# The feed-forward input product of a two-block network: seven block products per tile in place of eight, on one core

## The chip, the cores and the metric

One Trainium2 chip, of which the program uses one core. A core has a matrix engine (TensorE, PE in the rows), a vector engine (VectorE, DVE), a scalar engine (ScalarE, ACT), a general engine (GpSimd, POOL) and a queue engine that issues transfers (SyncE, SP). Each works through its own instructions in order, and semaphores hold one back for another. The metric is the device time of one execution in microseconds (us), the median of several runs.

## The reference, cut to what matters

The network is an attention layer, a recurrent layer and then a second block whose last part is a gated feed-forward layer. Only that part is touched:

```
n2 = _rmsnorm(h, pre_ffn_gain)                     # 1024 tokens x 1024
gu = jnp.einsum('bsd,df->bsf', n2, w_ffn_in)       # 1024 x 5632: gate half, up half
ff = jax.nn.silu(gu[..., :D_FF]) * gu[..., D_FF:]  # D_FF = 2816
ff = jnp.einsum('bsf,fd->bsd', ff, w_ffn_out)      # back to 1024
h = h + _rmsnorm(ff, post_ffn_gain)
```

All inputs and the output are float32.

## The kernel before, in words

The program is a row of stages; each ends when all its engines have met at a barrier and the stage's semaphores are cleared. A float32 product is made from two rounded parts of each operand, a high part (the rounded copy) and a low part (what is left), as high·high + high·low + low·high: three matmuls for each 128-row slice of the contraction. The high part of a weight tile is a ScalarE copy, the low part a VectorE subtraction (`low`, L54).

The stage before, `project_stage`, leaves the normed tokens turned and split in `xT` (two tiles of 128 x 8 x 1024: high, low) and has the first weight tile loaded (`begun`).

`ffn_in_stage` (L3176, names beginning `ffi`) walks over 22 tiles of 128 gate columns and the 128 up columns that belong to them. For a tile, gate and up (u = 0, 1) are each multiplied with two halves of 512 tokens, over 8 slices and 3 part products: 2 x 2 x 8 x 3 = 96 matmuls of 512 columns (L3223), into four PSUM banks; a second set of four serves the next tile. ScalarE applies silu to the two gate banks (L3247), VectorE multiplies with the up banks into `hT` (L3271), which keeps all 22 tiles x 1024 tokens in SBUF. The next weights are loaded (L3207) when VectorE has split the tile before. TensorE waits for the banks (`done`) and for the low parts (`low_out`).

`ffn_out_stage` (L3278, names beginning `g8`, in the trace `g`) multiplies `hT` with the output weights in two halves of 512 columns. Each half is 22 steps; a step loads 128 weight rows (256 KB), splits `hT`'s slice (ScalarE L3370, VectorE L54) and the weights (L3373, L54) into double buffers, and issues 24 matmuls (L3356). Then come the norm, the residual and the stores. Between stages TensorE runs a few idle products (`run_idle`, L60).

Of the kernel before, what the change touches and what calls it, by code (L numbers as in the profile page):

```python
# [7 lines left out]
F32 = mybir.dt.float32  # L8
F32R = mybir.dt.float32r
# [4 lines left out]
P = 128  # L14
D = 1024
# [3160 lines left out]
def ffn_in_stage(nc, ap, xT, hT, begun, idle=0):  # L3176

    turns = FF // P // 2  # L3180
    wv = ffn_in_weights(ap)
    with Stage(nc, "ffi") as st:
        w = [begun.tile[:, u, :, :] for u in range(2)]
        wh = [st.sb(f"wh{u}", [P, KT, P], F32R) for u in range(2)]
        wl = [st.sb(f"wl{u}", [P, KT, P], F32R) for u in range(2)]
        g = st.sb("g", [P, LAT])
        acc = [[st.ps(f"acc{b}{i}") for i in range(4)] for b in range(2)]
        w_in = begun.landed
        high_out, low_out, summed = ([st.sem(f"{n}{u}") for u in range(2)] for n in ("high_out", "low_out", "summed"))
        silu, done = st.sem("silu"), st.sem("done")  # L3190

        def tiles(eng, tile):

            with eng.Fori(0, turns - 1) as j:
                tile(j * 2, 0, (j, 1))
                tile(j * 2 + 1, 1, (j + 1, 0))
            tile(2 * turns - 2, 0, (turns - 1, 1))
            tile(2 * turns - 1, 1, None)

        with nc.Block() as block:  # L3200
            @block.sync
            def _(sp):
                def tile(t, b, following):
                    if following is not None:
                        for u in range(2):
                            sp.wait_ge(low_out[u], t + 1)
                            sp.dma_start(w[u][:, :, :], wv[following[0], following[1], u]).then_inc(w_in[u], 16)  # L3207

                tiles(sp, tile)

            @block.tensor
            def _(pe):
                pe.sem_inc(done, 2)
                run_idle(pe, acc[0][0][:, :], xT[0][:, 0, 0:P], xT[0][:, 0, 0:512], idle)

                def tile(t, b, following):
                    pe.wait_ge(done, t + 1)
                    for u in range(2):
                        pe.wait_ge(low_out[u], t + 1)
                        for h in range(2):  # L3220
                            for k in range(KT):
                                for n, (v, x) in enumerate(((wh, 0), (wh, 1), (wl, 0))):
                                    mm = pe.matmul(acc[b][2 * u + h][:, :], v[u][:, k, :], xT[x][:, k, h * 512:(h + 1) * 512],  # L3223
                                                   start=(k == 0 and n == 0), stop=(k == KT - 1 and n == 2))
                        mm.then_inc(summed[u], 1)

                tiles(pe, tile)
                if idle:
                    pe.wait_ge(done, 2 * turns + 1)
                    run_idle(pe, acc[0][0][:, :], xT[0][:, 0, 0:P], xT[0][:, 0, 0:512], 6)  # L3230

            @block.scalar
            def _(act):
                def split(t, u):
                    act.wait_ge(w_in[u], t * 16 + 16)
                    nc.scalar.copy(wh[u][:, :, :], w[u][:, :, :]).then_inc(high_out[u], 1)  # L3236

                for u in range(2):
                    split(0, u)

                def tile(t, b, following):
                    act.wait_ge(summed[0], t + 1)
                    if following is not None:
                        split(t + 1, 0)
                    act.wait_ge(done, t + 2)
                    for h in range(2):
                        nc.scalar.activation(g[:, h * 512:(h + 1) * 512], acc[b][h][:, :], ACT.Silu).then_inc(silu, 1)  # L3247
                    if following is not None:
                        act.wait_ge(summed[1], t + 1)
                        split(t + 1, 1)  # L3250

                tiles(act, tile)

            @block.vector
            def _(dve):
                def split(t, u):
                    dve.wait_ge(high_out[u], t + 1)
                    low(dve, wl[u][:, :, :], w[u][:, :, :], wh[u][:, :, :]).then_inc(low_out[u], 1)

                for u in range(2):  # L3260
                    split(0, u)

                def tile(t, b, following):
                    if following is not None:
                        split(t + 1, 0)
                    dve.wait_ge(summed[1], t + 1)
                    if following is not None:
                        split(t + 1, 1)
                    dve.wait_ge(silu, t * 2 + 2)
                    for h in range(2):  # L3270
                        ins = dve.tensor_tensor(hT[:, bass.ds(t, 1), h * 512:(h + 1) * 512], g[:, h * 512:(h + 1) * 512].unsqueeze(1),  # L3271
                                                acc[b][2 + h][:, :].unsqueeze(1), ALU.mult)
                    ins.then_inc(done, 1)

                tiles(dve, tile)


def ffn_out_stage(nc, w, gain, hT, H2, out, idle=0):  # L3278
# [5 lines left out]
    with Stage(nc, "g8") as st:  # L3284
        wr = [st.sb(f"wr{s}", [P, 512]) for s in range(2)]
        wh = [st.sb(f"wh{s}", [P, 512], F32R) for s in range(2)]
# [11 lines left out]
        w_in = [st.sem(f"w_in{s}") for s in range(2)]  # L3298
        x_in = [st.sem(f"x_in{r}") for r in range(LT)]
# [4 lines left out]
        def program(eng, step, evac):  # L3304

            step(0, 0, 0, "first")
            for half in range(2):
                step(half * kt + 1, 1, 1, "")
                with eng.Fori(1, kt // 2 - 1) as j:
                    for s in range(2):  # L3310
                        step(j * 2 + (half * kt + s), j * 2 + s, s, "")
                step(half * kt + kt - 2, kt - 2, 0, "")
                step(half * kt + kt - 1, kt - 1, 1, "last")
                if half == 0:
                    step(kt, 0, 0, "first")
                evac(half)
# [7 lines left out]
        with nc.Block() as block:  # L3324
            @block.sync
            def _(sp):
                for s in range(2):
                    sp.dma_start(wr[s][:, :], wv[0, s]).then_inc(w_in[s], 16)
                for half in range(2):
                    with sp.Fori(0, kt // 2 - 1) as j:  # L3330
                        for s in range(2):
                            sp.wait_ge(w_low, j * 2 + (half * kt + s + 1))
                            sp.dma_start(wr[s][:, :], wv[half, 2:].rearrange("(j s) p n -> s j p n", s=2)[s, j]).then_inc(w_in[s], 16)
                    if half == 0:
                        sp.dma_start(row[:, :, :], gain.rearrange("(h n) -> h n", h=2).partition_broadcast(P)).then_inc(row_in, 16)
# [12 lines left out]
            def _(pe):  # L3348
                def step(n, k, s, place):
# [12 lines left out]
                run_idle(pe, acc[LT - 1][:, 0:P], hT[:, 0, 0:P], hT[:, 0, 0:P], idle)  # L3362
# [237 lines left out]
```

## Time and profile before

| | us |
|---|---|
| median of 3 runs | 4367.24 (4367.16 to 4370.6) |
| the profiled execution: its span, first to last instruction | 4373.1 |
| feed-forward input stage, ScalarE's first copy to TensorE's last issued product | 3623.46 to 4104.53 |
| feed-forward output stage, ScalarE's first copy to the span's end | 4107.23 to 4373.1 |

In the profiled execution TensorE is busy for 4006.2 us (92% of the span), VectorE for 1793.8, ScalarE for 1455.5, GpSimd for 687.3. The profile has no time of the execution other than this span; it is 5.9 us above the median of the runs, which were timed without a profile. A row of the timeline has the start and length in us, the engine, the source line, the operation, what it writes and reads, and in brackets how long the engine had been idle and who released it.

### The profile page before, as it was taken

The page shows a single profiled execution, that of the slowest core. Times are in us where ns is not written, and L with a number is a line of the kernel's source. Part 1 is how long each engine was busy: PE and PEld are TensorE (multiplying, and loading weights), DVE is VectorE, ACT ScalarE, POOL GpSimd, SP SyncE. Part 2 cuts the span into 40 slices and gives each one's busy share as a digit, 9 for nine tenths or more (in the row PEclk, how much of TensorE's full clock was granted, in tenths as well). Part 3 has the DMA queues.
Part 4 walks back from the last instruction along what each step waited for, and adds up shares of the span by engine and source line. Part 5 has one row for each costly group of instructions (what it writes and reads, how often), then busy time and mean ns, then how long its engine had stood idle before and what let it go on. Part 6 is the DMA issues. An engine that isn't in the chain of part 4 may idle for free. (4 is left out here: it accounts for less than half of the span.)

```text
span 4373.1 us, 83873 instructions
## 1 busy us (share of the span) xinstructions
PE 4006.2 (92%) x35140; PEld 3268.1 (75%) x35140; DVE 1793.8 (41%) x3271; ACT 1455.5 (33%) x3118; POOL 687.3 (16%) x549
## 2 busy tenths in 40 slices
PE   8999899998999996699998899988978899999998
PEld 2789888776889993589998344467975677888886
DVE  3323344555532117545554644754124362111234
ACT  2111177555521115433332500043124652212133
POOL 0000064100100491233332700010000000000001
PEclk9999999999999997799999799999988999999999
DMA  8223453102423476522222502152242231111121
GB/s 345 74 94 119 116 98 82 34 19 78 168 75 98 152 242 225 172 49 69 70 63 54 188 21 82 39 198 82 87 150 84 80 121 49 49 50 50 34 91 72
DMA packets 291297, 439.84 MB, mean 101 GB/s; under 512 B 76980, under 2 KB 210708, under 8 KB 286399
## 3 DMA queue, kind: packets, MB, share of 16 engines
q1 hardware_dynamic: 290664, 429.81, 31.0%
q8 instruction: 260, 4.26, 0.4%
q10 hardware_dynamic: 288, 5.07, 0.3%
q14 instruction: 85, 0.70, 0.1%
HBM read 315.76 MB, written 124.03 MB: 101 GB/s over the span
## 5 line engine op out<-in xcount | busy, mean ns | idle before, releaser
L416 PE MATMUL g_acc<-g_wh,l_x_high 128*128 128x320 f32 (+5 forms) x1824 | 590.0, 323 | 12.2 <-DVE g_o L464 6.8
L416 PE MATMUL g_acc<-g_wh,l_x_low 128*128 128x320 f32 (+5 forms) x1824 | 588.7, 323 | 0.0
L416 PE MATMUL g_acc<-g_wl,l_x_high 128*128 128x320 f32 (+5 forms) x1824 | 588.7, 323 | 0.0
L416 PEld LDWEIGHTS g_acc<-g_wh,l_x_high 128*128 128x128 f32 x1824 | 345.4, 189 | 18.9 <-DVE g_o L464 7.1
L416 PEld LDWEIGHTS g_acc<-g_wl,l_x_high 128*128 128x128 f32 x1824 | 345.6, 189 | 2.8
L416 PEld LDWEIGHTS g_acc<-g_wh,l_x_low 128*128 128x128 f32 x1824 | 345.2, 189 | 2.3
L440 ACT COPY g_o<-g_acc 128x320 f32<-128x320 f32 (+6 forms) x120 | 54.5, 454 | 768.3 <-PE g_acc L416 744.6
L464 DVE COPY g_o<-g_acc 128x320 f32<-128x320 f32 (+6 forms) x120 | 62.6, 524 | 576.2 <-PE g_acc L416 543.9
L3223 PE MATMUL ffi_acc<-l4a_x_high,ffi_wh 128*128 128x512 f32 x704 | 274.0, 389 | 0.9 <-DVE ffi_wl L54 0.9
L3223 PE MATMUL ffi_acc<-l4a_x_high,ffi_wl 128*128 128x512 f32 x704 | 273.9, 389 | 0.0
L3223 PE MATMUL ffi_acc<-l4a_x_low,ffi_wh 128*128 128x512 f32 x704 | 273.9, 389 | 0.0
L54 DVE TENSOR_TENSOR ffi_wl<-l4a_first_w,ffi_wh 128x1024 fp32r<-128x1024 f32 x44 | 53.8, 1225 | 385.3 <-ACT ffi_wh L3236 385.3
L3443 POOL TENSOR_TENSOR g_x<-g_x,g_o 128x512 f32<-128x512 f32 x8 | 11.1, 1394 | 1055.0 <-ACT g_o L3381 1054.9
L3223 PEld LDWEIGHTS ffi_acc<-l4a_x_high,ffi_wh 128*128 128x128 f32 x704 | 132.1, 188 | 28.8 <-issue 1.3
L3223 PEld LDWEIGHTS ffi_acc<-l4a_x_low,ffi_wh 128*128 128x128 f32 x704 | 132.1, 188 | 27.4
L3223 PEld LDWEIGHTS ffi_acc<-l4a_x_high,ffi_wl 128*128 128x128 f32 x704 | 132.1, 188 | 27.4
L852 POOL TENSOR_TENSOR na_bias<-na_table,na_mask 128x640 f32<-128x640 f32 x40 | 60.9, 1562 | 537.8 <-DMA na_mask<-in_window_mask 537.2
L3356 PE MATMUL g_acc<-g_wh,g_hh 128*128 128x512 f32 x352 | 137.6, 391 | 1.9 <-DVE g_wl L54 1.9
L3169 POOL TENSOR_TENSOR pj_o<-pj_o,pj_g 128x1024 f32<-128x1024 f32 x18 | 42.9, 2382 | 609.5 <-ACT pj_g L2977 609.5
L3356 PE MATMUL g_acc<-g_wl,g_hh 128*128 128x512 f32 x352 | 137.7, 391 | 0.0
L3356 PE MATMUL g_acc<-g_wh,g_hl 128*128 128x512 f32 x352 | 137.5, 391 | 0.0
L3236 ACT CAST ffi_wh<-l4a_first_w 128x1024 fp32r<-128x1024 f32 x44 | 46.3, 1054 | 269.1 <-PE ffi_acc L3223 266.0
(537 smaller groups left out, 9275.5 us busy)
## 6 DMA issues: line engine op xcount, KB each, us to landing
scan_F<-s_FE SPq DMA_DIRECT2D x160, 192.0 KB, 3.9
s_FE<-feat_f SPq DMA_DIRECT2D x10, 2304.0 KB, 7.8
l4a_first_w<-in_w_ffn_in SPq DMA_DIRECT2D x44, 512.0 KB, 3.8
g_cu<-s_U SPq DMA_DIRECT2D x24, 768.0 KB, 5.4
pj_o<-s_O SPq DMA_DIRECT2D x26, 512.0 KB, 4.5
front_w<-in_attn_ada_w SPq DMA_DIRECT2D x8, 1536.0 KB, 11.1
front_w<-in_rec_ada_w SPq DMA_DIRECT2D x8, 1536.0 KB, 13.0
g_wr<-in_w_ffn_out SPq DMA_DIRECT2D x44, 256.0 KB, 2.7
```

The costliest lines, as they stand in the source:

```text
L54: return eng.tensor_tensor(to, src, hi.bitcast(F32), ALU.subtract)
L416: mm = pe.matmul(acc[r][:, 0:it["n"]], left, right, start=(k == 0 and q == 0), stop=(k == kt - 1 and q == 2))
L440: nc.scalar.copy(o[r][:, 0:it["n"]], acc[r][:, 0:it["n"]]).then_inc(emptied[r], 1)
L464: dve.tensor_copy(o[r][:, 0:it["n"]], acc[r][:, 0:it["n"]]).then_inc(emptied[r], 1)
L852: pool.tensor_tensor(bias[h % 2][:, c, CTX:SMAX], table[h % 2][:, off * HD:off * HD + 640], mask[:, c, :], ALU.add).then_inc(bias_ready, 1)
L3169: pool.tensor_tensor(o[m % 2][:, :], o[m % 2][:, :], g[m % 2][:, :], ALU.mult).then_inc(gated, 1)
L3223: mm = pe.matmul(acc[b][2 * u + h][:, :], v[u][:, k, :], xT[x][:, k, h * 512:(h + 1) * 512], start=(k == 0 and n == 0), stop=(k == KT - 1 ...
L3236: nc.scalar.copy(wh[u][:, :, :], w[u][:, :, :]).then_inc(high_out[u], 1)
L3356: mm = pe.matmul(acc[m][:, :], a[s][:, m * P:(m + 1) * P], v[s][:, :], start=(place == "first" and i == 0), stop=(place == "last" and i == 2))
L3443: pool.tensor_tensor(x[m][:, 0, :], x[m][:, 0, :], o[m][:, 0, :], ALU.add).then_inc(out_a, 1)
```

## The change

For a tile, the four weight blocks A11, A12 (gate columns with the lower and upper 512 contraction rows) and A21, A22 (up columns) and the four token blocks B11, B21 (tokens 0 to 511) and B12, B22 (tokens 512 to 1023) give the four results C11, C12 (gate), C21, C22 (up) by seven block products of 12 matmuls each, 84 a tile:

S1 = A21+A22, S2 = S1-A11, S3 = A11-A21, S4 = A12-S2; T1 = B12-B11, T2 = B22-T1, T3 = B22-B12, T4 = T2-B21.
Products 1 to 7: A11·B11, A12·B21, S4·B22, A22·T4, S1·T1, S2·T2, S3·T3.
C11 = 1+2; C12 = 1+6+5+3; C21 = 1+6+7-4; C22 = 1+6+7+5.

The token sums T are made once, at the start of the stage (VectorE, one operand each from GpSimd, and split by ScalarE and VectorE); the weight sums S are made for each tile by GpSimd. Products 1, 6 and 7 add up in one bank, and ScalarE copies that bank out after each of them (R1, R2, R3); product 3 is added to the bank of product 5. VectorE makes the four results from the copies and the other banks. The low and high parts of the left operands go through a ring of 8. The gated units are stored to memory (`HT`), and the output stage loads a slice of 512 KB in each of its 44 steps. Both stages are written out without loops. The first block's code now stands in a function of its own, in a stage of its own (`lm`).

```diff
-def ffn_in_stage(nc, ap, xT, hT, begun, idle=0):
+def ffn_in_stage(nc, ap, xT, HT, begun, idle=0):
...
+    order = [(0, 1), (0, 2)]
+    for t in range(T):
+        order += [(t + 1, 1), (t + 1, 2)] * (t + 1 < T) + [(t, q) for q in (5, 6, 7, 4, 3)]
+    bank_of = {1: 0, 6: 0, 7: 0, 2: 1, 5: 2, 3: 2, 4: 3}
...
+                def load(t):
+                    if t >= 2:
+                        sp.wait_ge(low_out, at[t - 2, 3] + 1)
+                        sp.wait_ge(s_out, 4 * (t - 1))
...
             @block.tensor
...
+                for i, (t, q) in enumerate(order):
+                    a = acc[t % 2][bank_of[q]]
+                    pe.wait_ge(low_out, i + 1)
+                    if t == 0 and q in x_ready:
+                        pe.wait_ge(x_dve, x_ready[q])
+                    if q == 6:
+                        pe.wait_ge(r1_out, t + 1)
+                    if q == 7:
+                        pe.wait_ge(r2_out, t + 1)
+                    if q == 3:
+                        pe.wait_ge(c22_out, t + 1)
...
+            @block.gpsimd
...
+                pool.tensor_tensor(d2[:, :, :], plain(B22[0]), plain(B22[1]), ALU.add).then_inc(x_pool, 1)
+                sums(0)
+                pool.tensor_tensor(d4, plain(B21[0]), plain(B21[1]), ALU.add).then_inc(x_pool, 1)
+                for t in range(1, T):
+                    sums(t)
             @block.scalar
...
+                act.wait_ge(x_dve, 9)
+                nc.scalar.copy(T4[0][:, :, :], d4).then_inc(x_act, 1)
+                for i, (t, q) in enumerate(order):
+                    b = acc[t % 2]
+                    if q == 1:
+                        act.wait_ge(prod, i + 1)
+                        if t:
+                            act.wait_ge(c11_out, t)
+                        nc.scalar.copy(R[0], b[0][:, :]).then_inc(r1_out, 1)
+                    if q == 6:
+                        act.wait_ge(prod, i + 1)
...
+                        nc.scalar.copy(R[1], b[0][:, :]).then_inc(r2_out, 1)
...
+                    if i + RING < len(order):
+                        high_of(i + RING)
+                    if q == 2:
+                        act.wait_ge(c11_out, t + 1)
+                        nc.scalar.activation(g1[t % 2][:, :], g1[t % 2][:, :], ACT.Silu).then_inc(silu1, 1)
...
-def ffn_out_stage(nc, w, gain, hT, H2, out, idle=0):
+def ffn_out_stage(nc, ident, w, gain, HT, H2, out, idle=0):
...
+                def load(n):
+                    s = n % 2
+                    if n >= 2:
+                        sp.wait_ge(h_low, n - 1)
+                    sp.dma_start(hr[s][:, :], HT[n % kt * P:(n % kt + 1) * P, :]).then_inc(h_in[s], 16)
+                    if n >= 2:
+                        sp.wait_ge(w_low, n - 1)
+                    sp.dma_start(wr[s][:, :], wv[n // kt, n % kt]).then_inc(w_in[s], 16)
...
-                    nc.scalar.copy(hh[s][:, :].unsqueeze(1), hT[:, bass.ds(k, 1), :]).then_inc(h_high, 1)
+                    act.wait_ge(h_in[s], 16 * (n // 2 + 1))
+                    nc.scalar.copy(hh[s][:, :], hr[s][:, :]).then_inc(h_high, 1)
```

VectorE at the start of the feed-forward input stage, before: the first tile's two low parts, and then the loop.

```order
L54 TENSOR_TENSOR ffi_wl0<-l4a_first_w,ffi_wh0 128x1024
L54 TENSOR_TENSOR ffi_wl1<-l4a_first_w,ffi_wh1 128x1024
L3194 UNCONDITIONAL_BRANCH
L3194 ISA
L54 TENSOR_TENSOR ffi_wl0<-l4a_first_w,ffi_wh0 128x1024
```

VectorE at the same place now; `wl0` to `wl7` is the ring of low parts, `d1`, `d3`, `late` and `h` hold token sums, `T2l` to `T4l` and the write to `l4a_x_low` are the low parts of T2, T3, T4 and T1.

```order
L54 TENSOR_TENSOR ffi_wl0<-l4a_first_w,ffi_wh0 128x512
L54 TENSOR_TENSOR ffi_wl1<-l4a_first_w,ffi_wh1 128x512
L3366 TENSOR_TENSOR ffi_d3<-l4a_x_high,l4a_x_low 128x2048
L54 TENSOR_TENSOR ffi_wl2<-ffi_w1,ffi_wh2 128x512
L3368 TENSOR_TENSOR ffi_d1<-l4a_x_high,l4a_x_low 128x2048
L54 TENSOR_TENSOR ffi_wl3<-ffi_w1,ffi_wh3 128x512
L3371 TENSOR_TENSOR ffi_d1<-ffi_d3,ffi_d1 128x2048
L3374 TENSOR_TENSOR ffi_d3<-ffi_late,ffi_d3 128x2048
L3376 TENSOR_TENSOR ffi_late<-ffi_late,ffi_d1 128x2048
L54 TENSOR_TENSOR ffi_wl4<-ffi_S1,ffi_wh4 128x512
L54 TENSOR_TENSOR l4a_x_low<-ffi_d1,l4a_x_high 128x4x512
L54 TENSOR_TENSOR ffi_T2l<-ffi_late,ffi_T2h 128x2048
```

Two low parts have become a line of low parts and 2048-element sums, of which the fifth product waits for the one before the last shown.

ScalarE at the start of the same stage, before: two copies, and then the loop, in which a copy of the next weights and the silu of this tile's banks alternate.

```order
L3236 CAST ffi_wh0<-l4a_first_w 128x1024
L3236 CAST ffi_wh1<-l4a_first_w 128x1024
L3194 UNCONDITIONAL_BRANCH
L3194 ISA
L3235 ISA
L3236 ACT_TABLE_LOAD
```

ScalarE now, from the high part of T4 to the second bank copy of tile 0 (`acc00` is the bank of products 1, 6 and 7 of tile 0, `acc10` that of tile 1).

```order
L3327 CAST ffi_T4h<-ffi_h 128x2048
L3334 COPY ffi_R1<-ffi_acc00 128x512
L3313 CAST ffi_wh0<-ffi_S4 128x512
L3313 CAST ffi_wh1<-l4a_first_w 128x512
L3352 ACT_TABLE_LOAD
L3352 ACTIVATE ffi_g10<-ffi_g10 128x512
L3334 COPY ffi_R1<-ffi_acc10 128x512
L3313 CAST ffi_wh2<-l4a_first_w 128x512
L3313 CAST ffi_wh3<-ffi_S1 128x512
L3352 ACTIVATE ffi_g11<-ffi_g11 128x512
L3313 CAST ffi_wh4<-ffi_S2 128x512
L3339 COPY ffi_d1<-ffi_acc00 128x512
```

The copies that TensorE waits for before products 6 and 7 of tile 0 (the second row and the last) stand behind the high part of T4 and, the last one, behind the copy of tile 2's first weights (the fourth row).

## Rows read from the trace of the kernel before

**Rows 1.** The page's first line.

```profile
span 4373.1 us, 83873 instructions
```

**Rows 2.** Stretches: us, busy us of each engine (instructions), granted clock, DMA share, GB/s.

```profile
3500.00:3505.00 5.00, 5.00 (x13) 3.84 (x13) 4.69 (x8) 4.41 (x6) 0.00 (x0) 0.51 0.97 360
3505.00:3605.00 100.00, 93.80 (x464) 77.67 (x463) 59.20 (x101) 54.34 (x177) 0.00 (x0) 1.00 0.31 109
3650.00:4100.00 450.00, 450.00 (x1987) 372.59 (x1986) 74.52 (x83) 86.92 (x100) 0.00 (x0) 1.00 0.16 46
4112.00:4117.00 5.00, 5.00 (x17) 3.94 (x16) 1.52 (x2) 0.18 (x1) 0.00 (x0) 0.66 0.30 105
```

**Rows 3.** Timeline, borders of the feed-forward input stage.

```profile
3623.46 1.99 ACT L3236 CAST ffi_wh<-l4a_first_w 128x1024 fp32r<-128x1024 f32 x2 [2.92 <-PEq L105]
...
4104.53 0.39 PE L3223 MATMUL ffi_acc<-l4a_x_high,ffi_wl 128*128 128x512 f32 x1
...
4104.96 1.28 DVE L3271 TENSOR_TENSOR l_hT<-ffi_g,ffi_acc 128x512 f32<-128x512 f32 x2 [18.18 <-PE ffi_acc L3223]
...
4107.23 1.04 ACT L3370 CAST g_hh<-l_hT 128x1024 fp32r<-128x1024 f32 x1 [12.07 <-PEq L105]
...
4111.58 0.47 PE L3356 MATMUL g_acc<-g_wh,g_hh 128*128 128x512 f32 x1 [1.86 <-DVE g_wl L54]
4111.89 0.39 PE L3356 MATMUL g_acc<-g_wl,g_hh 128*128 128x512 f32 x1
```

**Rows 4.** Timeline, handovers TensorE to ScalarE (4082.77) and back (3614.10).

```profile
4082.77 0.39 PE L3223 MATMUL ffi_acc<-l4a_x_high,ffi_wl 128*128 128x512 f32 x1
...
4083.20 1.05 ACT L3236 CAST ffi_wh<-l4a_first_w 128x1024 fp32r<-128x1024 f32 x1 [8.85 <-PE ffi_acc L3223]
...
3614.10 2.15 ACT L3033 ACTIVATE pj_t<-pj_pn,main_gains 128x128 f32<-128x128 f32 x8
...
3616.40 0.87 PE L2958 MATMUL pj_pn<-main_ident,pj_t 128*128 128x128 f32 x3 [7.45 <-ACT pj_t L3033]
```

**Rows 5.** Groups by line and shape: xcount | busy us, mean ns | idle before.

```profile
L1012 ACT COPY gqa_probT<-gqa_pt 128x512 f32<-128x512 f32 x128 | 68.8, 589 | 101.9 <-PE gqa_pt L939 101.9
...
L3373 ACT CAST g_wh<-g_wr 128x512 fp32r<-128x512 f32 x44 | 27.1, 616 | 2.0 <-DMA g_wr<-in_w_ffn_out 1.8
...
L1325 ACT ACTIVATE feat_z<-feat_pz 128x2048 f32<-128x2048 f32 x10 | 18.8, 1878 | 0.1
...
L3247 ACT ACT_TABLE_LOAD x10 | 12.8, 1283 | 0.2
...
L54 DVE TENSOR_TENSOR g_hl<-l_hT,g_hh 128x1024 fp32r<-128x1024 f32 x44 | 53.9, 1226 | 151.2 <-ACT g_hh L3370 151.2
...
L54 DVE TENSOR_TENSOR g_wl<-g_wr,g_wh 128x512 fp32r<-128x512 f32 x44 | 30.2, 686 | 1.2 <-ACT g_wh L3373 1.2
...
L2077 POOL TENSOR_TENSOR g_cu<-g_cu,g_ctaps 128x1536 f32<-128x1536 f32 x24 | 85.8, 3573 | 300.9 <-DMA g_cu<-s_U 300.9
L1792 POOL TENSOR_TENSOR scan_GK<-scan_GB,scan_masks 128x512 f32<-128x512 f32 x40 | 50.1, 1273 | 0.0
```

**Rows 6.** Timeline, VectorE and GpSimd side by side in an earlier stage.

```profile
2425.10 1.93 DVE L2333 TENSOR_TENSOR hyp_plus<-hyf_taps 128x1024 f32<-128x1024 f32 x1
...
2426.03 2.13 POOL L2245 TENSOR_TENSOR hyf_fk<-hyf_fk,hyf_fr 128x512 f32<-128x512 f32 x1
2426.96 2.28 DVE L2335 TENSOR_TENSOR hyp_minus<-hyf_taps 128x1024 f32<-128x1024 f32 x1
2428.23 2.14 POOL L2247 TENSOR_TENSOR hyf_fk<-hyf_fk,hyf_cst 128x512 f32<-128x512 f32 x1
```

**Rows 7.** Transfers: xcount, KB each, median us from issue to landing.

```profile
l4a_first_w<-in_w_ffn_in SPq DMA_DIRECT2D x2, 512.0 KB, 6.2
...
pj_x<-s_H SPq DMA_DIRECT2D x8, 512.0 KB, 3.4
...
out<-g_x SPq DMA_DIRECT2D x8, 512.0 KB, 2.6
```

More of the change, by code:

```diff
@@ L3190, in ffn_in_stage @@
[L3190 to L3198, printed above, removed]
+        w = [begun.tile, st.sb("w1", [P, 2, KT, P])]
+        S = [st.sb(f"S{i + 1}", [P, KH, P]) for i in range(4)]
+        wh = [st.sb(f"wh{r}", [P, KH, P], F32R) for r in range(RING)]
@@ L3202, in _ @@
             def _(sp):
[L3203 to L3209, printed above, removed]
+                def load(t):
+                    if t >= 2:
+                        sp.wait_ge(low_out, at[t - 2, 3] + 1)
+                        sp.wait_ge(s_out, 4 * (t - 1))
+                    for u in range(2):
+                        sp.dma_start(w[t % 2][:, u, :, :], wv[t // 2, t % 2, u]).then_inc(w_in[t % 2], 16)
@@ L3211, in _ @@
+                load(1)
+                load(2)
+                for t in range(T):
+                    if t + 3 < T:
+                        load(t + 3)
+                    sp.wait_ge(h_out, 2 * t + 2)
+                    sp.dma_start(HT[t * P:(t + 1) * P, :], h[:, t % 2, :]).then_inc(stored[t % 2], 16)
+                for b in range(2):
+                    sp.wait_ge(stored[b], 16 * (T // 2))
             @block.tensor
             def _(pe):
-                pe.sem_inc(done, 2)
                 run_idle(pe, acc[0][0][:, :], xT[0][:, 0, 0:P], xT[0][:, 0, 0:512], idle)
[L3216 to L3225, printed above, removed]
@@ L3227, in _ @@
-                tiles(pe, tile)
-                if idle:
-                    pe.wait_ge(done, 2 * turns + 1)
-                    run_idle(pe, acc[0][0][:, :], xT[0][:, 0, 0:P], xT[0][:, 0, 0:512], 6)
+                for i, (t, q) in enumerate(order):
[9 more added lines that the diff above has]
+                        pe.wait_ge(c22_out, t + 1)
+                    if q == 1 and t >= 2:
+                        pe.wait_ge(r3_out, t - 1)
+                    if q == 2 and t >= 2:
+                        pe.wait_ge(c11_out, t - 1)
+                    if q == 5 and t >= 2:
+                        pe.wait_ge(c12_out, t - 1)
+                    if q == 4 and t >= 2:
+                        pe.wait_ge(c21_out, t - 1)
+                    for k in range(KH):
+                        for n, (v, x) in enumerate(((wh, 0), (wh, 1), (wl, 0))):
+                            mm = pe.matmul(a[:, :], v[i % RING][:, k, :], right[q][x][:, k, :],
+                                           start=(q not in (6, 7, 3) and k == 0 and n == 0), stop=(k == KH - 1 and n == 2),
+                                           skip_group_check=q in (6, 7, 3))
+                    mm.then_inc(prod, 1)
@@ L3232, in _ @@
             @block.scalar
             def _(act):
[L3234 to L3250, printed above, removed]
@@ L3252, in _, with high_of @@
-                tiles(act, tile)
+                def high_of(i):
+                    t, q = order[i]
+                    landed(act, t)
+                    if q in (5, 6, 7, 3):
+                        act.wait_ge(s_out, 4 * t + {5: 1, 6: 2, 7: 3, 3: 4}[q])
+                    if i >= RING:
+                        act.wait_ge(prod, i - RING + 1)
+                    nc.scalar.copy(wh[i % RING][:, :, :], left_of(t, q)).then_inc(high_out, 1)
+                for i in range(4):
+                    high_of(i)
@@ L3254, in _ @@
             @block.vector
             def _(dve):
[L3256 to L3273, printed above, removed]
@@ L3304, in program @@
         def program(eng, step, evac):
-            step(0, 0, 0, "first")
+            step(0, "first")
             for half in range(2):
[L3308 to L3313, printed above, removed]
+                for k in range(1, kt - 1):
+                    step(half * kt + k, "")
+                step(half * kt + kt - 1, "last")
                 if half == 0:
-                    step(kt, 0, 0, "first")
+                    step(kt, "first")
                 evac(half)
```

253 lines of the change are left out of this document (196 added, 57 removed).

## The prediction

> **What bounds the kernel now.** I read the page first, then the stretches, the timeline at the borders of the touched stages, and the groups by shape for prices. The profiled span is 4373.1 us [rows 1], 5.9 above the median of the runs, 4367.24 us; I work out a difference within the profiled execution and add it to the median. In the feed-forward input stage nothing but TensorE counts: between 3650 and 4100 us it is busy for all of 450.00 us, at a granted clock of 1.00, while VectorE has 74.5 and ScalarE 86.9 us of work and GpSimd none [rows 2]. 1987 matmuls in 450.00 us are 0.2265 us each; a block product of 12 takes 2.72 us. Whatever removes a matmul here shows in full, and whatever stops TensorE too. I put time 0 at ScalarE's first copy of the stage, 3623.46; TensorE's last slot then ends at 4104.53 + 0.23 - 3623.46 = 481.3 us [rows 3].
>
> **Removed.** 12 of 96 matmuls in each of 22 tiles, 264 x 0.2265 = 59.8 us. That is all the change can win; splitting is off TensorE's path before and stays so between tiles. The first product needs only half a weight tile split, 0.62 + 0.69 and handovers [rows 5]. With no stop at all, 154 products from 1.5 us on would end at 420.1 instead of 481.3: 61.2 us better.
>
> **Added at the start: the token sums.** Product 5 of tile 0 waits for T1's low part, 6 for T2's, 7 for T3's, 4 for T4's, and all of these stand in one VectorE queue with the first eight low parts. Prices: a 512-element VectorE operation is 0.69 us, one of 1024 is 1.23 [rows 5], so one of 2048 is about 2.31; following one another they come 0.09 apart less. Eight low parts, six sums and four low parts of T are 8 x 0.60 + 10 x 2.22 = 27.0 us. GpSimd has 1.27 us for 512 elements and 3.57 for 1536 [rows 5], which gives about 4.7 for 2048: two such sums, four weight sums of tile 0 and three of tile 1, 18.3 us until then. The Trainium skill (GPSIMD Engine Reference, 3.1 Elementwise — side-by-side cycle accounting) has 4497 ns for an add of 2048; by it the start would be 0.4 us shorter.
>
> Do the two engines work side by side? Where a GpSimd and a VectorE operation with two operands in SBUF meet, both get long: VectorE's 1024-element subtraction takes 2.28 us in place of 1.23, and the GpSimd operations beside it 2.13 and 2.14 in place of 1.27 [rows 5, 6]. The ends show turns: GpSimd's first ends at 2428.16, VectorE's 1.1 us later at 2429.24, GpSimd's next 1.1 after that. So I add the two queues, each waiting for the other's operation: 27.0 + 18.3 = 45.3, with handovers 46 us until T4's low part is done. From both sides: without any contention it is some 14 us earlier (VectorE then waits for loads and copies instead), and it can hardly be later than with the sums at 5.2 us each, +2.
>
> ScalarE's queue then carries the rest. Its copies R1 and R2 of tile 0, for which products 6 and 7 wait, stand behind T4's high part and, for R2, behind the copy of tile 2's first weights. That load waits for VectorE's ninth low part, which stands behind T4's. So: 46.0 + 0.6 for that low part; the pair of 512 KB transfers, 6.2 us [rows 7] (below that 3.8, above it 8); then ScalarE's eight operations of 0.5 to 0.6 [rows 5], a table load of 1.28 [rows 5] and a 0.9 us wait for VectorE, 6.5 together; 0.1 to TensorE. Product 7 of tile 0 starts at 59.4 us, where without a stop it would start at 1.5 + 6 x 2.72 = 17.8. The start costs 41.6 us. Products 1 to 6 lie in that time, whatever the clock.
>
> **Added in each tile: the stop between products 6 and 7.** Both add into one bank, and ScalarE must have copied it in between. From the issue of the last matmul to ScalarE's start is 0.43 us (4082.77 to 4083.20) [rows 4]; the copy is 0.59 [rows 5]; ScalarE's end at 3616.25 to TensorE's start at 3616.40 is 0.15 [rows 4]; and the first matmul after a wait holds the next one back by 0.31 instead of 0.23 (4111.58, 4111.89) [rows 3]. 0.43 + 0.59 + 0.15 + 0.08 - 0.23 = 1.02 us. Bounds 0.9 and 1.2. Tile 0 has it in the start; 21 x 1.02 = 21.4 us. The other waits are covered: C22, before product 3, has product 4's 2.72 us for a copy and an add (0.59 + 0.69 and handovers). In each tile ScalarE's queue is also held until a pair of weight transfers lands, 6.2 us after its issue. R2 is asked for 12 us after that issue (4.4 products), and some 4.5 us of ScalarE's work and its waits for VectorE stand between, so 1.3 us are left. VectorE's load is about 9 of 20 us, GpSimd's 5.
>
> **The clock.** After the idle start TensorE's clock will be at its lower level: at 3500 to 3505, after idling, 13 matmuls took 5.00 us at a granted 0.51 in place of 2.94 [rows 2]. I add 2.1 us, once. So the stage ends at 59.4 + 148 x 2.718 + 21.4 + 2.1 = 485.2, against 481.3: +3.9.
>
> **Added at the end.** Before, the last product's issue is followed by the output stage's first real product 7.05 us later (4104.53 to 4111.58) [rows 3]. Now: 0.43, C12 0.69, silu 0.66, the product of gate and up 0.73, the store 2.64 [rows 7], and the 0.99 us from VectorE's last end to the next stage's first copy (4106.24 to 4107.23) [rows 3], 6.14; then a load of 512 KB, 3.4 [rows 7], the copy 1.08, two low parts 1.23 + 0.69, 0.15, 6.55. 12.7 - 7.05 = +5.6 (bounds 4 and 8: store and load have 2.6 to 6.2 between them as rows). The clock there is low already before (17 matmuls in 5.00 us) [rows 2]; +0.5 for the longer idling, 0 to 0.9. In the 44 steps a load may take until ScalarE's next copy of that buffer: two steps of 5.44 us less 2.4 us of splitting, against 3.4 us landing; covered. The extra stage around the first block is one barrier more: between 0 and the 0.99 us above, I take 0.3.
>
> **Sum.** +3.9 + 5.6 + 0.5 + 0.3 = +10.3 us: 4377.5 us, slower by 0.24%. About 0.2% (8.7 us) is what a measurement can tell here, so this sits close to the edge.
>
> **Rivals.**
> A. The two engines don't hold each other up: the copies of x and the sums use other address patterns than those seen in [rows 6], and the 14.3 us of the start come back, 4363.2: no change. Against it: every meeting of two such operations that I found was lengthened. 0.13. This is the case that is not slower.
> B. The weights land late. If the pair takes longer than 7.5 us, ScalarE comes late to R2 in every tile, and each us beyond costs 20. For it: the pair's 6.2 is close, and the store of the units is on the same queue; against it: the stage moves little else (46 GB/s) [rows 2]. At 8.5 us: 4398. 0.12.
> C. The stops of 1 us make the clock fall in every tile: 21 x 2.1 = +44, 4421. Against it: from 3505 to 3605 TensorE was idle for 6.2 of 100 us and the clock stayed at 1.00 [rows 2]. The Trainium skill (TensorE: Matmul & The Clock Gate, A second HAM failure mode: psum-queue depth-cycling) says that frequent short idling between groups of matmuls makes the clock fall and rise again; by that rule this would be the case, and the trace disagrees. 0.03.
> D. A, and a stop of 0.5 us in place of 1.02: 4352, faster. 0.08.
> That the products stay at eight is no rival: 84 matmuls a tile stand in the program.
>
> **Chances.** The forecast has 0.64, with its own range 4369 to 4388 (start -3 to +4, stops -2.5 to +4, end -2 to +3); two thirds of it lie above 4376, the rest within 0.2%. Slower: 0.42 + B 0.12 + C 0.03 = 0.57. Same: 0.22 + A 0.13 = 0.35. Faster: D 0.08. Left out of 4361 to 4398 are D, C, half of B and a little of the rest.
>
> **What would show it.** Right: 1848 matmuls of 0.2265 us; TensorE idle four to five times in the first 60 us, the longest waits on VectorE's T1 and ScalarE's copies; product 7 of tile 0 near 59 us; VectorE's first low part beginning only after GpSimd's first sum, about 4.7 us; 21 idle stretches of about 1 us released by ScalarE's copy (0.9 in the rows); 12 to 13 us between the stages' products. Wrong: VectorE's sums at 2.3 us beside a busy GpSimd (A); ScalarE waiting for weights when R2 is due (B); matmuls 0.43 us apart between tiles (C). The forecast falls if product 7 starts before 50 us or the stops are not near 1 us.

## The result, and the profile after

The changed kernel takes 4376.58 us (median of 14 runs, 4372.39 to 4387.14), the kernel before 4367.20 us (14 runs, 4359.76 to 4370.73). The ratio is 1.0027, 95% interval 1.0019 to 1.0035: slower, by 8 to 15 us. Forecast were 4377.5 us and +10.3. The ratios below leave out one run each of e1_order (5702.56 us) and e4_tail (12214.75 us), far slower than their fellows.

The profiled spans differ by less, 4376.0 against 4373.1 us [rows 1]; the page's first line of after:

```profile
span 4376.0 us, 83640 instructions
```

In the after trace ScalarE's first copy of the input stage comes at 3619.17, before at 3623.46 [rows 3], though up to there the work is the same but for one barrier. So I compare lengths inside the touched stages. First the windows of after: us, busy us (instructions) of TensorE, its weight loads, VectorE, ScalarE and GpSimd, granted clock, DMA share, GB/s.

```profile
3650.00:3676.00 26.00, 9.59 (x23) 6.71 (x21) 17.09 (x14) 9.97 (x16) 8.72 (x4) 0.63 0.15 40
3676.00:3681.00 5.00, 4.96 (x12) 3.92 (x13) 1.40 (x2) 0.41 (x1) 3.08 (x3) 0.50 0.02 3
3680.00:4100.00 420.00, 403.89 (x1755) 327.87 (x1754) 189.76 (x266) 135.62 (x244) 105.34 (x77) 1.00 0.24 74
4112.00:4117.00 5.00, 2.99 (x14) 2.54 (x14) 2.08 (x3) 2.90 (x4) 0.00 (x0) 0.76 0.76 252
```

Before, TensorE had no idle time from 3650 to 4100 [rows 2]. Now it works 9.59 of the first 26 us shown and loses 16.1 of the 420 after 3680. What it waited for in the stage (us in total, times, longest):

```profile
PE ffi_acc L3270 <- ACT ffi_d L3339: 24.6, 21, 9.2
PE ffi_acc L3270 <- DVE ffi_wl L54: 7.6, 3, 3.8
PE ffi_acc L3270 <- ACT ffi_R L3334: 7.2, 1, 7.2
PE ffi_acc L3270 <- DVE l4a_x_low L54: 5.2, 1, 5.2
```

`ffi_d` at L3339 is the copy R2, for which product 7 waits; one of its 21 waits is 9.24 us in tile 0, the others are 0.77 each. Tile 2's 0.77 (at 3718.52) stands among the three waits for `ffi_wl`: there a low part ended at 3718.38 and the copy at 3718.37. So tiles 1 to 21 have a stop each. The start in the timeline, in the order of time:

```profile
3619.12 4.53 POOL L3298 TENSOR_TENSOR ffi_late<-l4a_x_high,l4a_x_low 128x2048 f32<-128x2048 f32 x1 [315.41 <-POOLq L105]
3619.17 1.14 ACT L3313 CAST ffi_wh<-l4a_first_w 128x512 fp32r<-128x512 f32 x2 [2.98 <-PEq L105]
3619.82 6.05 DVE L54 TENSOR_TENSOR ffi_wl<-l4a_first_w,ffi_wh 128x512 fp32r<-128x512 f32 x2 [1.64 <-ACT ffi_wh L3313]
...
3625.80 3.36 DVE L3366 TENSOR_TENSOR ffi_d<-l4a_x_high,l4a_x_low 128x2048 f32<-128x2048 f32 x1
3626.97 3.33 POOL L3292 TENSOR_TENSOR ffi_S<-l4a_first_w 128x512 f32<-128x512 f32 x1
...
3629.08 1.77 DVE L54 TENSOR_TENSOR ffi_wl<-ffi_w,ffi_wh 128x512 fp32r<-128x512 f32 x1
...
3630.77 3.38 DVE L3368 TENSOR_TENSOR ffi_d<-l4a_x_high,l4a_x_low 128x2048 f32<-128x2048 f32 x1
...
3631.96 6.57 POOL L3300 TENSOR_TENSOR ffi_h<-l4a_x_high,l4a_x_low 128x2048 f32<-128x2048 f32 x1
3634.07 5.00 DVE L54 TENSOR_TENSOR ffi_wl<-ffi_w,ffi_wh 128x512 fp32r<-128x512 f32 x1
3639.00 2.28 DVE L3371 TENSOR_TENSOR ffi_d<-ffi_d 128x2048 f32<-128x2048 f32 x1
...
3648.73 3.37 DVE L54 TENSOR_TENSOR ffi_T2l<-ffi_late,ffi_T2h 128x2048 fp32r<-128x2048 f32 x1
...
3648.96 0.76 PE L3270 MATMUL ffi_acc<-l4a_x_high,ffi_wh 128*128 128x512 f32 x1 [5.21 <-DVE l4a_x_low L54]
...
3654.83 1.75 DVE L54 TENSOR_TENSOR ffi_wl<-ffi_S,ffi_wh 128x512 fp32r<-128x512 f32 x1
...
3658.70 1.76 DVE L54 TENSOR_TENSOR ffi_wl<-l4a_first_w,ffi_wh 128x512 fp32r<-128x512 f32 x1
...
3660.74 2.29 DVE L54 TENSOR_TENSOR ffi_T4l<-ffi_h,ffi_T4h 128x2048 fp32r<-128x2048 f32 x1 [0.29 <-ACT ffi_T4h L3327]
...
3661.34 0.77 PE L3270 MATMUL ffi_acc<-ffi_T2h,ffi_wh 128*128 128x512 f32 x1 [7.21 <-ACT ffi_R L3334]
...
3663.66 0.99 SPq L3234 DMA_DIRECT2D l4a_first_w<-in_w_ffn_in  x2
...
3669.37 0.62 ACT L3313 CAST ffi_wh<-l4a_first_w 128x512 fp32r<-128x512 f32 x1 [7.66 <-DMA l4a_first_w<-in_w_ffn_in]
...
3675.32 0.58 ACT L3339 COPY ffi_d<-ffi_acc 128x512 f32<-128x512 f32 x1
...
3676.04 0.76 PE L3270 MATMUL ffi_acc<-ffi_T3h,ffi_wh 128*128 128x512 f32 x1 [9.24 <-ACT ffi_d L3339]
```

The turns are to be seen in the durations. VectorE's 2048 elements take 2.28 us at 3639.00, where GpSimd is done, and 3.36 at 3625.80, beside it; a 512-element low part beside GpSimd's second long sum takes 5.00 in place of 0.69, GpSimd's 512 elements 3.33 in place of 1.27 [rows 5]. T4's low part ends at 3663.03, 43.9 us after ScalarE's first copy. Then come the load of tile 2, its landing 5.7 us later (6.2 in [rows 7]), ScalarE's queue, and product 7 at 56.9.

The stop, as in every tile, and the border, in two pieces of the timeline of after:

```profile
3697.70 0.58 ACT L3339 COPY ffi_d<-ffi_acc 128x512 f32<-128x512 f32 x1 [1.82 <-PE ffi_acc L3270]
...
4093.57 0.39 PE L3270 MATMUL ffi_acc<-ffi_T2h,ffi_wl 128*128 128x512 f32 x1
...
4093.99 0.58 ACT L3339 COPY ffi_d<-ffi_acc 128x512 f32<-128x512 f32 x1 [4.09 <-PE ffi_acc L3270]
...
4094.72 0.47 PE L3270 MATMUL ffi_acc<-ffi_T3h,ffi_wh 128*128 128x512 f32 x1 [0.77 <-ACT ffi_d L3339]
...
4097.56 0.39 PE L3270 MATMUL ffi_acc<-ffi_T4h,ffi_wh 128*128 128x512 f32 x1
```

```profile
4102.77 0.39 PE L3270 MATMUL ffi_acc<-l4a_x_high,ffi_wl 128*128 128x512 f32 x1
...
4104.59 0.69 DVE L3429 TENSOR_TENSOR ffi_h<-ffi_late 128x512 f32<-128x512 f32 x1 [0.70 <-ACT ffi_late L3355]
...
4105.31 0.32 SPq L3242 DMA_DIRECT2D s_HT<-ffi_h  x1
...
4109.18 0.32 SPq L3484 DMA_DIRECT2D g_hr<-s_HT  x1
...
4112.80 1.04 ACT L3528 CAST g_hh<-g_hr 128x1024 fp32r<-128x1024 f32 x1 [8.24 <-DMA g_hr<-s_HT]
...
4115.85 0.47 PE L3512 MATMUL g_acc<-g_wh,g_hh 128*128 128x512 f32 x1 [2.01 <-DVE g_wl L54]
```

From the last issue of product 6 to the first of 7 are 1.15 us in place of 0.23, and product 7's twelve take 2.84 in place of 2.72: 1.05 us a stop; ScalarE's copy begins 0.42 after product 6's last issue, as in [rows 4]. At the border, 13.08 us lie between the products, 7.05 before [rows 3]: 2.54 until the store is issued, 3.87 from there to the load's issue, 3.62 until ScalarE has the slice, 3.05 until the product.

### The profile page after: what moved, and what is told of

Its sections match the earlier page's. It is cut to its first block and busy times, and to the rows that moved or that the text cites. A ratio compares the mean times of both kernels' runs of the same rounds, so it can differ in the third digit from the quotient of the medians.

```text
span 4376.0 us, 83640 instructions
## 1 busy us (share of the span) xinstructions
PE 3959.8 (90%) x34876; PEld 3221.0 (74%) x34876; DVE 1955.9 (45%) x3479; ACT 1516.5 (35%) x3279; POOL 825.9 (19%) x639
## 5 line engine op out<-in xcount | busy, mean ns | idle before, releaser
L3169 POOL TENSOR_TENSOR pj_o<-pj_o,pj_g 128x1024 f32<-128x1024 f32 x18 | 42.8, 2379 | 608.4 <-ACT pj_g L2977 608.4
L3270 PE MATMUL ffi_acc<-l4a_x_high,ffi_wh 128*128 128x512 f32 x352 | 140.0, 398 | 12.0 <-DVE ffi_wl L54 6.8
L2077 POOL TENSOR_TENSOR g_cu<-g_cu,g_ctaps 128x1536 f32<-128x1536 f32 x24 | 85.4, 3559 | 302.1 <-DMA g_cu<-s_U 302.0
L3270 PE MATMUL ffi_acc<-l4a_x_low,ffi_wh 128*128 128x512 f32 x352 | 139.5, 396 | 0.0
L3270 PE MATMUL ffi_acc<-l4a_x_high,ffi_wl 128*128 128x512 f32 x352 | 139.2, 395 | 0.0
L54 DVE TENSOR_TENSOR g_wl<-g_w,g_wh 128x768 fp32r<-128x768 f32 (+4 forms) x88 | 78.7, 953 | 127.2 <-ACT g_wh L430 127.0
L54 DVE TENSOR_TENSOR g_hl<-g_hr,g_hh 128x1024 fp32r<-128x1024 f32 x44 | 53.9, 1225 | 153.2 <-ACT g_hh L3528 153.2
L1012 ACT COPY gqa_probT<-gqa_pt 128x512 f32<-128x512 f32 x144 | 74.8, 565 | 126.0 <-PE gqa_pt L939 126.0
L2508 PE MATMUL inv_bank<-hy_Y,inv_G 128*128 128x512 f32 x256 | 112.0, 600 | 2.3 <-DMA inv_G<-in_idft 2.3
L1069 DVE TENSOR_REDUCE gqa_mx<-gqa_scores 128x1 f32<-128x1280 f32 (+1 forms) x80 | 102.1, 1277 | 18.5 <-PE gqa_scores L923 11.4
```

Source lines behind the costliest of these rows:

```text
L54: return eng.tensor_tensor(to, src, hi.bitcast(F32), ALU.subtract)
L1012: nc.scalar.copy(probT[w % 2][:, tl[0]:tl[-1] + 1, :], pt[n % NPT][:, 0:len(tl) * P].rearrange("p (b t) -> p b t", t=P)).then_inc(turned, 1)
L1069: dve.tensor_reduce(mx[:, w % 2:w % 2 + 1], src[:, a:a + n], AX.X, ALU.max, negate=True).then_inc(maxed, 1)
L2077: link(pool.tensor_tensor(u[:, :, :], u[:, :, :], self.taps[c % 2][:, :, :], ALU.mult))
L2508: mm = pe.matmul(bank[i][:, :], G[:, i, j, r, :], Y[:, j, 2 * r + e, :], start=(j == 0 and r == 0), stop=(j == 3 and r == 1))
L3169: pool.tensor_tensor(o[m % 2][:, :], o[m % 2][:, :], g[m % 2][:, :], ALU.mult).then_inc(gated, 1)
```

## The experiments

All were timed in 5 rounds beside the kernel before, whose median was 4370.6 to 4370.9 us there, so ratios to it are compared. The changed kernel itself was timed only in the first session, where before had 4367.20; a difference of about 0.1% between it and an edit of it is therefore read from the stages. Where an edit leaves a piece alone, two traces agree within about 0.5 us (changed and e4_tail in the first three columns). Theory: the token sums with the two engines' turns, then ScalarE's queue, make the start; one bank copy makes 1 us a tile; the passage through memory makes the border. The rival was put for each piece. The table holds us after ScalarE's first copy of the stage (T4's low part done, product 7 of tile 0, the last product's issue = stage), from there to the output stage's first product (border), from it to the end (rest), all from one trace each, and the ratio.

| kernel | T4 low | product 7 | stage | border | rest | ratio (95%) |
|---|---|---|---|---|---|---|
| before | – | – | 481.1 | 7.05 | 261.5 | 1 |
| changed | 43.9 | 56.9 | 483.6 | 13.1 | 260.2 | 1.0027 (1.0019–1.0035) |
| e1_order | 43.7 | 54.7 | 460.1 | 13.2 | 260.2 | 0.9967 (0.9954–0.9980) |
| e2_nosums | – | 26.2 | 452.4 | 13.2 | 261.5 | 0.9954 (0.9941–0.9966) |
| e3_queue | 45.6 | 38.5 | 474.3 | 13.1 | 261.9 | 0.9999 (0.9990–1.0008) |
| e4_tail | 43.9 | 57.2 | 484.1 | 7.1 | 262.5 | 1.0013 (1.0004–1.0022) |
| e5_passage | – | – | 481.6 | 12.2 | 262.5 | 1.0015 (1.0006–1.0024) |
| e6_turns | 41.7 | 54.8 | 482.1 | 13.3 | 262.9 | 1.0014 (1.0005–1.0023) |
| e9_dve | 40.7 | 54.0 | 480.7 | 13.2 | 259.9 | 1.0011 (1.0002–1.0020) |
| e7_all | 42.8 | 40.6 | 451.3 | 7.2 | 261.9 | 0.9931 (0.9917–0.9944) |
| e10_best | 38.2 | 34.0 | 445.4 | 7.2 | 262.7 | 0.9922 (0.9909–0.9936) |
| e11_look | 38.2 | 33.9 | 441.9 | 7.1 | 262.7 | 0.9913 (0.9897–0.9928) |

**The stop.** The edit puts the next tile's second product between products 6 and 7:

```diff
-        order += [(t + 1, 1), (t + 1, 2)] * (t + 1 < T) + [(t, q) for q in (5, 6, 7, 4, 3)]
+        order += [(t + 1, 1)] * (t + 1 < T) + [(t, 5), (t, 6)] + [(t + 1, 2)] * (t + 1 < T) + [(t, q) for q in (7, 4, 3)]
```

> The changed kernel with one edit: the next tile's second product stands between products 6 and 7 instead of ahead of product 5. Theory (each tile loses 1.01 us because ScalarE must empty the bank between 6 and 7): tiles 1 to 20 lose nothing any more, the last tile has no next one and keeps its stop; 20 x 1.01 = 20 us off and 0.6 us at the start, 4376.6 - 21 = about 4356, and the 0.77 us idle rows on ffi_d are gone but for one. Rival (ScalarE's queue is late at that place, so the wait moves on to the next product that needs a copy): the idle shows up ahead of product 3 or 7 again and the time stays above 4370.

The stage is 23.5 us shorter, and the kernel faster than before. TensorE's waits in e1_order from 3680 to the stage's end, and its window:

```profile
PE ffi_acc L3270 <- ACT ffi_d L3339: 0.8, 1, 0.8
```
```profile
3680.00:4070.00 390.00, 390.00 (x1721) 322.85 (x1721) 187.12 (x265) 136.59 (x242) 115.78 (x78) 1.00 0.26 79
```

One stop is left, in the last tile; nothing took the place of the others. The rival falls. Twenty stops of 1.05 are 21.0, the start gives 2.2 (0.6 expected).

**The sums.** The edit drops the GpSimd and VectorE sums, T1 to T4's splits and their waits, and gives the products plain slices:

```diff
-        right = {1: B11, 2: B21, 3: B22, 4: T4, 5: T1, 6: T2, 7: T3}
-        x_ready = {5: 6, 6: 7, 7: 8, 4: 10}
+        right = {1: B11, 2: B21, 3: B22, 4: B21, 5: T1, 6: B11, 7: T1}
+        x_ready = {}
...
```

> The changed kernel without the token sums: the sums T1 to T4, their splits and the waits on them are left out, and products 4 to 7 take plain slices of x, so the output is another one. Weight sums, products, bank copies and the passage through memory stay. Theory (the sums and their turns with the weight sums are the start's cost): product 7 of tile 0 starts about 20 us after the stage's first copy in place of 56.9, 37 us off, about 4340. Rival (most of the start is the landing of the weights, the table load and a low clock): product 7 starts at 35 or later, 4355 or more.

Product 7 starts at 26.2: 30.7 us off, between the two expectations and nearer the theory; the ratio, 0.9954, lies halfway between theirs (4340 and 4355 us are 0.9938 and 0.9972). TensorE and ScalarE in e2_nosums:

```profile
3648.54 0.76 PE L3269 MATMUL ffi_acc<-l4a_x_high,ffi_wh 128*128 128x512 f32 x1 [7.64 <-ACT ffi_d L3325]
```
```profile
3641.87 0.62 ACT L3310 CAST ffi_wh<-l4a_first_w 128x512 fp32r<-128x512 f32 x1 [9.66 <-DMA l4a_first_w<-in_w_ffn_in]
```

Without any sum, ScalarE still waits for tile 2's weights ahead of R2, and TensorE for R2. So of the 39.1 us that the start costs (56.9 less the 17.8 of a start without a stop), 30.7 go with the sums; 8.4 are this queue and the first waits.

**ScalarE's queue.** The edit puts R1 and R2 of tile 0 ahead of T4's high part and product 4's low part ahead of T4's sum; the load of tile 2 waits for that low part:

```diff
...
-                        sp.wait_ge(low_out, at[t - 2, 3] + 1)
+                        sp.wait_ge(low_out, at[t - 2, 4] + 1)
...
```

> The changed kernel with the start's queues in another order: ScalarE copies tile 0's bank twice before T4's high part and before it waits for tile 2's weights, VectorE makes product 4's low part ahead of T4's sum, and the load of tile 2 waits for that low part in place of product 3's. Theory (after the sums, 12 us of the start are only the order in ScalarE's queue behind T4 and the landing): product 6 starts near 34 us, 7 near 38, 4 near 46 in place of 42, 56.9 and 59.6; 14 us off, about 4363. Rival (the landing of tile 2's weights sets the start wherever the copies stand): product 7 starts early, but the time is given back as a wait for tile 2's first low part; less than 6 us off, above 4370.

Product 7 comes 18.4 us earlier, at 38.5 as expected, but the stage is only 9.3 us shorter (expected 14). TensorE in e3_queue shows what is late next:

```profile
3656.17 0.47 PE L3270 MATMUL ffi_acc<-ffi_T3h,ffi_wh 128*128 128x512 f32 x1 [0.77 <-ACT ffi_d L3329]
...
3663.40 0.77 PE L3270 MATMUL ffi_acc<-ffi_T4h,ffi_wh 128*128 128x512 f32 x1 [4.23 <-DVE ffi_T4l L54]
...
3671.34 0.47 PE L3270 MATMUL ffi_acc<-l4a_x_high,ffi_wh 128*128 128x512 f32 x1 [2.48 <-DVE ffi_late L3408]
```

T4's low part now ends the wait, and then C22, which stands in VectorE's queue behind weight splits; that one I had not seen. Tile 2's landing is no longer waited for, so the rival falls too.

**The border.** The last store's wait moves to the output stage's third load, and ahead of the last tiles stands

```diff
...
+                    if t == T - 4:
+                        nxt.load(sp)
...
```

which loads two slices of units and of weights into tiles that outlive the stage; the fillers go from 20 to 10.

> The changed kernel with the border to the output stage eased: the first two slices of units and of output weights are loaded during the input stage, the last store is waited for only in the output stage's third load, and TensorE's 20 filler products there are 10. Theory (the store, then the load, are what made the border 13.1 us long): the border becomes 7 to 8 us; 5.2 us off there and up to 1.4 us given back if the clock is lower afterwards, about 4372. Rival (the border is the barrier and TensorE's fillers, not the passage): less than 2 us off, 4375 or more.

The border is 7.1 us, 5.9 less; the rest is 262.5 in place of 260.2. In e4_tail the output stage's first matmuls

```profile
4113.19 0.77 PE L3532 MATMUL g_acc<-g_wh,g_hh 128*128 128x512 f32 x1 [1.40 <-DVE g_wl L54]
4113.76 0.63 PE L3532 MATMUL g_acc<-g_wl,g_hh 128*128 128x512 f32 x1
```

start at the lower clock: in the first 5 us from there 12 are issued at a granted 0.53, in the changed kernel 22 at 1.00. So 2.3 us are given back, more than the 1.4 allowed for. The ratio falls by 0.14%, 6 us; the intervals overlap, and the gain rests on the border in the trace. The barrier stays as it was, so it isn't the cause; the fillers were halved here, so they are told apart by the next kernel.

The passage was also put alone on the kernel before, its loops written out:

```diff
...
+                    sp.wait_ge(done, t + 3)
+                    sp.dma_start(HT[t * P:(t + 1) * P, :], h[:, b, :]).then_inc(stored[b], 16)
...
```

> The kernel before, with its eight block products a tile, and only the passage through memory added: the gated units are stored a tile at a time and loaded again in the output stage, which is that of the changed kernel. Theory (the passage costs at the border alone: last store, then first load): the input stage stays at 481 us, the border is 13.1 us in place of 7.05; 6 us slower than before, ratio 1.0014. Rival (the loads and stores also hold TensorE inside the stages): TensorE idles inside either stage and the ratio is 1.0025 or more.

Ratio 1.0015. The stage is as before (481.6), the border 12.2: 5.1 us for the passage itself, with all 20 fillers as before. The other 0.9 of the changed kernel's 6.0 is mostly the longer way from the last block product to the last unit (C12, silu and product one after the other): the store is issued 2.54 us after the last product's issue there and 1.74 in e5_passage (4096.08 to 4097.82). That was not tried by itself. TensorE's waits in e5_passage name none inside the stages but the borders'.

**The turns.** GpSimd begins tile 1's weight sums when T4's low part is done:

```diff
+                    if t == 1:
+                        pool.wait_ge(x_dve, 10)
```

> The changed kernel with one edit: GpSimd begins tile 1's weight sums only when T4's low part is done, so that they no longer run beside VectorE's work on the token sums. Theory (the two engines take turns at SBUF, and three of tile 1's weight sums held VectorE up by 1.1 us each): T4's low part ends 3.2 us earlier, product 7 of tile 0 starts near 53.7 us in place of 56.9; 3 us off. Rival (they work side by side and VectorE's longer durations have another cause): T4's low part and product 7 come at the same time as now, no gain, or a loss because tile 1's sums are late.

T4's low part ends 2.1 us earlier, product 7 too, the stage 1.5. The direction is the theory's, the size two thirds: VectorE then waits for ScalarE's T4 high part, 1.36 us in place of 0.29. In e6_turns:

```profile
3659.89 2.29 DVE L54 TENSOR_TENSOR ffi_T4l<-ffi_h,ffi_T4h 128x2048 fp32r<-128x2048 f32 x1 [1.36 <-ACT ffi_T4h L3329]
```

Then GpSimd's two long sums go to VectorE:

```diff
-                pool.tensor_tensor(d2[:, :, :], plain(B22[0]), plain(B22[1]), ALU.add).then_inc(x_pool, 1)
+                dve.tensor_tensor(d2[:, :, :], plain(B22[0]), plain(B22[1]), ALU.add).then_inc(x_pool, 1)
```

(and the same for d4)

> The changed kernel with GpSimd's two token sums of 2048 elements moved to VectorE's queue, which gets 2 x 2.28 us more; GpSimd keeps the weight sums. Theory (turns: GpSimd's 4.53 and 6.57 us stood in VectorE's way nearly in full): T4's low part ends about 4.5 us earlier than now, near 39.4, and the time falls by 4 to 5 us. Rival (side by side): VectorE's queue is longer by 4.6 us, T4's low part ends at 48 or later, and the time rises by 4 to 5 us.

With 4.6 us more in its own queue, VectorE is done 3.2 us earlier, at 40.7; the rival said 48 or later. The stage is 2.9 us shorter, where 4 to 5 us of the time were expected. In e9_dve the line

```profile
3663.51 2.29 DVE L54 TENSOR_TENSOR ffi_T4l<-ffi_h,ffi_T4h 128x2048 fp32r<-128x2048 f32 x1 [1.36 <-ACT ffi_T4h L3325]
```

stands 38.4 us after ScalarE's first copy (3625.11), and in the changed kernel 41.6. Beside the durations above this settles the turns. The Trainium skill (SBUF — State Buffer, Who interferes with whom) says that a VectorE instruction with two inputs in SBUF contends with a GpSimd instruction that reads SBUF, and that the port pair which the two share is an exclusive lock. The traces agree: 0.69 us of work took 5.00 beside 6.57.

**All together.** The edits of e1, e3, e4 and e6, and tile 0's R3 and C22 early:

> The changed kernel with the edits put together: the next tile's second product between 6 and 7; the start's queues in the other order, and tile 0's third bank copy and C22 early too; tile 1's weight sums after T4; the border eased. Theory (the costs are separate and add): product 4 of tile 0 starts near 43 us, the input stage takes 446 us in place of 483.6, the border 7 to 8; 42 us below the changed kernel, ratio to before about 0.9925. Rival (removing one wait brings out the next: weights landing late for tiles 2 and 3): the stage takes 455 or more, ratio 0.9945 or above.

28 us faster than before, 451.3 us in the stage, between the two expectations. The costs add nearly (-23.5 - 9.3 - 1.5 + 0.5 = -33.8 by the single edits, -32.3 together, where R3 and C22 were moved besides), and the rival has a share. TensorE and ScalarE in e7_all:

```profile
3687.71 0.77 PE L3291 MATMUL ffi_acc<-ffi_T3h,ffi_wh 128*128 128x512 f32 x1 [4.51 <-ACT l_d L3366]
```
```profile
3684.42 0.62 ACT L3336 CAST ffi_wh<-ffi_w 128x512 fp32r<-128x512 f32 x1 [7.17 <-DMA ffi_w<-in_w_ffn_in]
```

R2 of tile 1 stands behind the split of tile 3's weights, which have not landed. Then e9's edit on top:

> All the edits put together as before, and GpSimd's two token sums moved to VectorE as well. Theory (the turns left in the start are GpSimd's two long sums): T4's low part ends 3 us earlier than in the version without this edit (42.8 us after the stage's first copy), the input stage takes 448 us in place of 451.3; ratio to before about 0.9924. Rival (the start is now set by the landing of tile 3's weights, which hold ScalarE up in tile 1): the 3 us are given back there as a longer wait ahead of tile 1's product 7, ratio 0.993.

T4's low part ends at 38.2, 4.6 earlier, the stage 5.9; the wait ahead of tile 1's product 7 stays (4.73) and gives nothing back. The ratio's 0.09% lies within the intervals. Last, that wait:

```diff
-    RING = 8
+    RING, LOOK = 8, 5
...
-                    if i + RING < len(order):
-                        high_of(i + RING)
+                    if RING <= i + LOOK < len(order):
+                        high_of(i + LOOK)
```

(VectorE's loop in the same way)

> The same version with one more edit: ScalarE and VectorE split the weights five products ahead in place of eight, so that the bank copies of a tile stand ahead of the split that waits for a landing. Theory (the 4.5 us wait ahead of tile 1's product 7 came from ScalarE's queue behind the landing of tile 3's weights): that wait is gone, the input stage takes about 444 us, ratio 0.9914. Rival (the weights themselves are late): the wait moves to the first low part of tile 3, TensorE idles there for 3 us or more, and the ratio is no better than without this edit.

The 4.73 us are gone, and TensorE's waits for weights' low parts are 3.0 us in all, 1.5 of them new; the rival asked for 3 or more in one place. The stage is 441.9, 3.5 less; the ratio's 0.09% again lies within the intervals. With 4334.06 us against 4370.61, ratio 0.9913, this kernel is faster than both.

## Why the prediction was right

- **Removed.** 59.8 us, and 61.2 with no stop at all. That each matmul less counts in full is seen in e1_order: in 390.00 us without idle time 1721 matmuls are 0.2266 us each, as before [rows 2]. The whole was not reached: e11_look's stage, with most stops gone, is 39.2 us below that of before.
- **The start.** Forecast 59.4 us for product 7, measured 56.9. T4's low part came at 43.9, not 46: VectorE's operations beside GpSimd, in the rows above, took some 15.5 us longer than alone, where 18.3 were added. VectorE's first low part didn't begin after GpSimd's first sum, as the sign had it; its row begins beside it, and the turn shows as length (6.05 for two). The pair of loads took 5.7, not 6.2; ScalarE from the landing to product 7 6.67 with the handover, forecast 6.6. The mechanism, turns and then one queue, is shown by e9_dve, e6_turns and e3_queue. What I did not see is that two late paths lay side by side: with the queue mended, T4 and C22 take half of the gain.
- **The stop.** Forecast 1.02 us, measured 1.05; e1_order took them away. The forecast left 1.3 us between the landing's queue and R2; ScalarE's idle time before R2 is 0.81 to 2.04 us in tiles 1 to 20 (1.82 in the row at 3697.70).
- **The clock.** +2.1 once: the twelve matmuls of tile 0's product 7 took 5.10 us (3676.04 to 3681.14) at a granted 0.50, 2.4 more than 2.72, and from 3681 to 4100 the granted clock is 1.00.
- **The stage.** Forecast +3.9, measured +2.5.
- **The border.** Forecast 12.7 us, measured 13.1. Up to the store 2.54 (2.51), store with barrier 3.87 (3.63), load 3.62 (3.4), from there 3.05 (3.15): the forecast had store and load a little short. The 0.66 and 0.73 for silu and product stand in no row shown, and the store's 2.64 is 2.6 in [rows 7].
- **The clock behind the border, the extra barrier.** For the clock +0.5 was forecast; in the changed kernel's trace the output stage began at the full clock and the rest is 1.4 us shorter than before. With the same border e6_turns began at the lower one, so one trace doesn't settle this term (see the last section). At the same clock before has 261.5, and e2_nosums, e3_queue and e7_all have 261.5 to 261.9: the loads in the 44 steps cost next to nothing, as forecast. The barrier's +0.3 can't be seen, as the first copy lies between 3614.4 and 3625.1.
- **The sum.** Medians +9.4, forecast +10.3; stage and border give +8.6. That the sum is nearer than its terms is in part luck: the start was 2.5 us short, stops, clock and border 1.3 over. The profiled spans differ by 2.9 only: -4.3 ahead of the stage, +2.5, +6.0, and -1.4 behind the border.
- **Rivals.** A and D fall with the turns and the 1.05. B has its mechanism (e2_nosums, e7_all), but in the changed kernel it acts in tile 0 only. C: with 21 stops between 3680 and 4100 the granted clock is 1.00. The Trainium skill (TensorE: Matmul & The Clock Gate, A second HAM failure mode: psum-queue depth-cycling) describes a kernel whose frequent short idling between groups of matmuls makes the clock fall and rise again. This trace doesn't show it: stops of 1 us every 20 left the clock at 1.00.

## What to carry to other kernels

Where a product adds into a bank that must first be emptied, an independent product belongs between: one changed line saved 23 us here. Price each start-up operation by the engines it excludes, and find the second latest path before mending the latest. A queue that waits for a landing should hold nothing behind it that TensorE needs soon.

## What the runs showed of the hardware

VectorE's queue became shorter by being given GpSimd's two sums (4.6 us more work, done 3.2 us earlier). The same 3600 us of work, unchanged but for one barrier, ended up to 10.7 us apart in single traces (3614.44 in e5_passage, 3625.11 in e9_dve), more than the difference in question.

And after the same border the clock was not the same: the output stage's first matmul took 0.47 us in the changed kernel and 0.77 in e6_turns, though in the 5 us ahead of it TensorE had been busy for 2.99 and 2.81 us. The length of the rest follows the clock in all twelve traces. With 22 matmuls in its first 5 us, at a granted 1.00, it is 259.9 to 260.2 us (changed, e1_order, e9_dve); with 15, at 0.65 or 0.66, 261.5 to 261.9 (before, e2_nosums, e3_queue, e7_all); with 12, at 0.50 to 0.53, 262.5 to 262.9 (e4_tail, e5_passage, e6_turns, e10_best, e11_look). What set the clock there stays open.
